# A decoder layer on eight cores: the front's weight pieces, matmuls and attention in another order

## The chip, the cores and the metric

The kernel runs on all 8 cores of one Trainium2 chip. Each core computes 64 of the 512 tokens and reads all weights; the cores exchange nothing. The metric is the device time of the slowest core in microseconds. Before the change it is 673.62 us, the median of 3 runs.

## The reference, cut to what matters

One layer: an input projection whose columns feed four groups, an output projection, a normalisation, a SwiGLU feed-forward of width 5632 and a second normalisation. All data is float32.

```python
(u_pool, c_a, c_g, d_q, d_k, d_v, i_q, i_k, i_w,
 n_q, n_ck, n_cv, n_sk, n_sv, n_wk, n_wv, n_g) = jnp.split(x @ w_in[l], IN_OFFSETS, axis=-1)
y_pool = _pool_mixer(u_pool, ...)                  # trailing means over 2/4/8/16, minus the token, mapped
y_conv = _conv_module(c_a, c_g, ...)               # a*sigmoid(gate), depthwise width 31, LN, silu, pointwise
y_dsa = _dsa_attention(d_q, d_k, d_v, i_q, i_k, i_w, ...)   # indexer scores, top 128 keys, softmax over them
y_nsa = _nsa_attention(n_q, n_ck, n_cv, n_sk, n_sv, n_wk, n_wv, n_g, ...)  # compressed + selected + window
mix = jnp.concatenate([y_pool, y_conv, y_dsa, y_nsa], axis=-1)
x = _layernorm(DN_ALPHA * x + mix @ w_out[l], ln1_g[l], ln1_b[l])
gate, up = jnp.split(x @ w_gate_up[l], 2, axis=-1)
x = _layernorm(DN_ALPHA * x + (jax.nn.silu(gate) * up) @ w_down[l], ln2_g[l], ln2_b[l])
```

The compressed branch flattens blocks of 32 tokens (31 of them, stride 16), multiplies them by a 4096 x 128 matrix each for keys and values, and goes through gelu and a second matrix.

## The kernel before, in words

**Pieces.** All weights, and the core's window of x, come from HBM as a stream of pieces, mostly 128 x 2048 float32 (1 MB), in the order of the table `STREAM`. SyncE (`sp`) issues one DMA a piece, in order, into a ring of raw slots. `raw` has 4 slots; `raw_late` has 5 that lie in the window of x (`xk`) and open when value pieces are used; `raw_last` (5), `raw_tail` and a slot in the tile of the probabilities open later. The table `GROWTH` says at which piece which slot joins and what must have happened ("window": a value piece is used; "keys", "probabilities", "values", "mixing": stages of the attention).

**Split.** A float32 piece is multiplied as two parts in a faster format. ScalarE copies the high part to `w_hi` (`high_through`, L951), then VectorE or, for the pieces named in `by_pool`, GpSimd subtracts to `w_lo` (`low_part`, L436), and TensorE multiplies. `w_hi` and `w_lo` have 3 slots: ScalarE's copy of a piece waits until the piece three earlier is used (`piece_used`). A raw slot is free once the low part is made. The pieces cmp and pw are not split; TensorE reads them in their raw slot.

**Kinds of pieces before the feed-forward.** x (4): the window of 512 tokens in 16 chunks of channels. `feature_slab` (L543 to L545): ikwg, dk, sk, wk, ck and cv, columns that all 512 tokens need, three matmuls of 512 columns a chunk, 48 a slab. `own_piece` (L558, L559): iq, dq, nq (and later gate, up), eight matmuls for the core's own tokens. `halo_piece` (L571 to L573): cg, ca, pool, twelve matmuls on 96 tokens. `value_piece` (L621 to L623): v, 48 matmuls of 384 columns. cmp (L800): the products of the compressed blocks, the piece being the stationary operand and 31 blocks the moving one. out: the output projection. pw: the pointwise map of the convolution.

**Order.** x with the slabs and iq, dq with v, nq, then cg and ca with the six attention tiles (`scores`, `add_distance`, `exponentials`, `normalise`, `turn`, `weigh`, one or two steps of them between pieces), then cmp with pool, then out with the rest of the pool, convolution and compressed branches. The top-keys search is 16 rounds of a maximum and a replacement on VectorE (L1200, L1201). The convolution's 8 products of 992 elements a partition are made by GpSimd (L521) and summed by VectorE (L1276). Every engine runs its own list in the order written out by hand, and waits on semaphores.

After the last out piece the rows are folded and normalised and turned for the feed-forward (gate, up and down pieces), which the change does not touch. Its pieces: 8 gate and up, 4 down a group, 11 groups.

## Time and profile before

| | |
|---|---|
| median of 3 runs | 673.62 us (671.11 to 675.85) |
| profiled execution | 671.4 us, span of its slowest core 669.6 us, of all cores 663.9 to 669.6 |
| TensorE, VectorE, ScalarE, GpSimd busy | 88%, 72%, 60%, 13% of the span |
| traffic of this core | 201.58 MB, mean 301 GB/s |
| granted TensorE clock | 0.969 of full on this core, 0.966 to 0.984 on all |

The profile is of one execution, on core 4. A busy share is a mean over stages with different limits, so the views below go by stretches. Matmul durations overlap; distances of starts tell the pace.

### The profile page before, as it was taken

How to read it: one execution, taken by the hardware profiler on the slowest of the kernel's cores; microseconds unless marked ns; L12 is line 12 of the kernel's file. 1: busy time of each engine (PE TensorE's matmuls, PEld its weight loads, DVE VectorE, ACT ScalarE, POOL GpSimd, SP SyncE). 2: the span in 40 equal slices, each digit the busy share in tenths (PEclk: the TensorE clock that was granted, in tenths of full speed). 3: DMA queues.
4: the chain of work that ended last, by engine and by line, in shares of the span. 5: the costliest groups of instructions: out<-in, count | busy, mean ns of one | idle time of the engine just before them, and what ended most of it. 6: DMA issues, size and time to landing. Idle time of an engine off the chain costs nothing.

```text
span 669.6 us, 6584 instructions; the slowest of 8 cores (663.9 to 669.6 us)
## 1 busy us (share of the span) xinstructions
PE 589.7 (88%) x2642; PEld 451.7 (67%) x2642; DVE 483.9 (72%) x385; ACT 405.1 (60%) x325; POOL 85.4 (13%) x40
## 2 busy tenths in 40 slices
PE   2999999999899888897999999999887877878795
PEld 1588868986688766475767677777665655656574
DVE  2615207968475697777979798999877877777796
ACT  3623423257641787566868788787766766666672
POOL 0442438500037001300000000000000000000000
PEclk9999999999886999889999999999989999999998
DMA  8984334889999999999999999999999999999990
GB/s 254 330 285 186 110 111 157 266 275 328 324 302 317 309 339 348 336 342 338 338 339 345 338 344 329 344 339 342 339 329 346 335 346 336 337 342 345 340 302 32
DMA packets 28637, 201.58 MB, mean 301 GB/s; under 512 B 3192, under 2 KB 3192, under 8 KB 4928
## 3 DMA queue, kind: packets, MB, share of 16 engines
q1 hardware_dynamic: 28384, 199.96, 88.6%
q0 software_dynamic: 224, 1.21, 0.5%
q8 instruction: 21, 0.34, 0.2%
q14 instruction: 8, 0.07, 0.0%
HBM read 200.63 MB, written 0.52 MB: 300 GB/s over the span
## 4 chain that ended last, share of the span: by engine, by line
PE 45%; DMA 28%; DVE 17%; ACT 7%; issue 2%; POOL 1%; DVEq 0%; SPq 0%; ACTq 0%
DVE w_lo L436 15%; DMA raw_late<-in_weights 10%; DMA raw_last<-in_weights 10%; DMA raw<-in_weights 8%; ACT w_hi L951 6%; PE psum L601 3%; PE psum L603 3%; PE psum L602 3%; PE psum L558 3%; PE psum L543 3%; PE psum L545 3%; PE psum L544 3%; PE psum L559 3%; PE psum L800 2%; PE psum L571 2%
## 5 line engine op out<-in xcount | busy, mean ns | idle before, releaser
L558 PE MATMUL psum<-w_hi,near 128*128 128x512 f32 x400 | 167.2, 418 | 35.1 <-DVE w_lo L436 32.8
L436 DVE TENSOR_TENSOR w_lo<-raw,w_hi 128x2048 fp32r<-128x2048 f32 (+1 forms) x53 | 121.9, 2308 | 55.3 <-ACT w_hi L951 55.0
L559 PE MATMUL psum<-w_lo,near 128*128 128x512 f32 x400 | 158.6, 396 | 0.0
L951 ACT CAST w_hi<-raw 128x2048 fp32r<-128x2048 f32 (+2 forms) x65 | 120.8, 1873 | 55.5 <-DMA raw<-in_weights 18.2
L436 DVE TENSOR_TENSOR w_lo<-raw_late,w_hi 128x2048 fp32r<-128x2048 f32 x57 | 130.1, 2289 | 30.3 <-ACT w_hi L951 29.9
L951 ACT CAST w_hi<-raw_late 128x2048 fp32r<-128x2048 f32 x58 | 110.4, 1909 | 44.9 <-DMA raw_late<-in_weights 21.1
L558 PEld LDWEIGHTS psum<-w_hi,near 128*128 128x128 f32 x400 | 75.8, 190 | 77.1 <-DVE w_lo L436 49.2
L436 DVE TENSOR_TENSOR w_lo<-raw_last,w_hi 128x2048 fp32r<-128x2048 f32 x46 | 104.6, 2288 | 16.9 <-ACT w_hi L951 16.9
L951 ACT CAST w_hi<-raw_last 128x2048 fp32r<-128x2048 f32 x46 | 87.4, 1909 | 32.5 <-DMA raw_last<-in_weights 16.2
L559 PEld LDWEIGHTS psum<-w_lo,near 128*128 128x128 f32 x400 | 76.3, 191 | 14.3 <-issue 0.2
L601 PE MATMUL psum<-w_hi,hidden 128*128 128x512 f32 x176 | 71.2, 404 | 9.3 <-DVE w_lo L436 9.3
L603 PE MATMUL psum<-w_hi,hidden 128*128 128x512 f32 x176 | 69.5, 395 | 0.0
L602 PE MATMUL psum<-w_lo,hidden 128*128 128x512 f32 x176 | 69.3, 394 | 0.0
L436 POOL TENSOR_TENSOR w_lo<-raw,w_hi 128x2048 fp32r<-128x2048 f32 (+1 forms) x12 | 51.4, 4305 | 50.6 <-ACT w_hi L951 50.6
L543 PE MATMUL psum<-xk,w_hi 128*128 128x512 f32 (+1 forms) x96 | 38.7, 403 | 14.7 <-DVE w_lo L436 14.6
L601 PEld LDWEIGHTS psum<-w_hi,hidden 128*128 128x128 f32 x176 | 33.5, 190 | 21.4 <-issue 13.4
L603 PEld LDWEIGHTS psum<-w_hi,hidden 128*128 128x128 f32 x176 | 33.5, 190 | 7.4
L544 PE MATMUL psum<-xk,w_hi 128*128 128x512 f32 (+1 forms) x96 | 38.3, 399 | 0.0
L545 PE MATMUL psum<-xk,w_lo 128*128 128x512 f32 (+1 forms) x96 | 38.2, 398 | 0.0
L602 PEld LDWEIGHTS psum<-w_lo,hidden 128*128 128x128 f32 x176 | 33.4, 190 | 6.4
L582 PE MATMUL psum<-w_hi,mix 128*128 128x512 f32 x64 | 27.4, 428 | 7.2 <-DVE w_lo L436 7.0
L543 PEld LDWEIGHTS psum<-xk,w_hi 128*128 128x128 f32 (+1 forms) x96 | 17.8, 186 | 20.6 <-DVE w_lo L436 15.1
(202 smaller groups left out, 713.0 us busy)
## 6 DMA issues: line engine op xcount, KB each, us to landing
raw<-in_weights SPq DMA_DIRECT2D x61, 1024.0 KB, 12.6
raw_late<-in_weights SPq DMA_DIRECT2D x60, 1024.0 KB, 19.1
raw_last<-in_weights SPq DMA_DIRECT2D x49, 1024.0 KB, 25.0
raw_tail<-in_weights SPq DMA_DIRECT2D x9, 1024.0 KB, 31.7
raw<-in_x SPq DMA_DIRECT2D x4, 1024.0 KB, 10.7
raw<-in_weights SPq DMA_DIRECT2D x4, 768.0 KB, 4.2
probs<-in_weights SPq DMA_DIRECT2D x2, 1024.0 KB, 9.5
raw<-in_weights SPq DMA_DIRECT2D x4, 256.0 KB, 26.2
```

What stands on the lines that cost most here:

```text
L436: engine.tensor_tensor(lo, raw_of(n), hi.bitcast(F32), ALU.subtract).then_inc(done, 1)
L543: nc.tensor.matmul(to, hi[:, cols], xk[:, 0, k, :], start=k == 0, stop=False)
L544: nc.tensor.matmul(to, hi[:, cols], xk[:, 1, k, :], start=False, stop=False)
L545: mm = nc.tensor.matmul(to, lo[:, cols], xk[:, 0, k, :], start=False, stop=k == KT - 1)
L558: nc.tensor.matmul(psum[:, bank, :], own[:, k, :], hi[:, cols], start=k == 0, stop=False)
L559: mm = nc.tensor.matmul(psum[:, bank, :], own[:, k, :], lo[:, cols], start=False, stop=k == last_k)
L571: nc.tensor.matmul(to, x_hi, hi[:, cols], start=k == 0, stop=False)
L582: nc.tensor.matmul(psum[:, 2 + b, :], mix[:, k, :], hi[:, cols], start=first, stop=False)
L601: nc.tensor.matmul(to, high, hi[:, cols], start=first and not below, stop=False)
L602: nc.tensor.matmul(to, high, lo[:, cols], start=False, stop=False)
L603: mm = nc.tensor.matmul(to, low, hi[:, cols], start=False, stop=last and below == 1)
L951: nc.scalar.copy(parts_of(at)[0], raw_of(at)).then_inc(hi_done, 1)
```

## The change

The stream before the feed-forward is put in another order, and each engine's list with it. x comes in 8 half pieces. ikwg, ck and cv are joined into four pieces ck (a quarter of the channels each), and dk, sk and wk into four pieces keys. Four rounds of x, ck, cg, ca and iq come first, then four rounds of keys, pool, nq and cmp, then pw, then v with dq, then out. Six accumulations run beside each other in six PSUM banks, each with a bank number of its own. The halo pieces read the window itself instead of copies. The ring begins with 5 raw slots (`raw_early`, given up at out 12) and has 6 in the window. GpSimd splits only v 0 to 2, dq 0 and 1 and gate 1.

```diff
-OUT_ORDER = [8, 9, 10, 11, 0, 1, 2, 3, 12, 13, 14, 15, 4, 5, 6, 7]
+OUT_ORDER = [0, 1, 2, 3, 4, 5, 6, 7, 12, 13, 14, 15, 8, 9, 10, 11]
-STREAM = [("x", 0), ("ikwg", 0), ("x", 1), ("x", 2), ("x", 3), ("dk", 0), ("iq", 0), ("sk", 0), ("iq", 1), ("wk", 0),
-          ("iq", 2), ("ck", 0), ("iq", 3), ("cv", 0), ("dq", 0), ("dq", 1), ("v", 0), ("dq", 2), ("v", 1), ("dq", 3),
-          ("v", 2), ("v", 3)] + quarters("nq") + quarters("cg") + quarters("ca") + \
-    [(_name, _i) for _i in range(4) for _name in ("cmp", "pool")] + \
-    [("out", k) for k in range(14)] + [("pw", 0)] + [("out", k) for k in range(14, KT)]
+STREAM = []
+for _i in range(4):
+    STREAM += [("x", 0), ("ck", 0), ("x", 1)] if _i == 0 else [("x", 2 * _i), ("x", 2 * _i + 1), ("ck", _i)]
+    STREAM += [("cg", _i), ("ca", _i), ("iq", _i)]
+for _i in range(4):
+    STREAM += [("keys", _i), ("pool", _i), ("nq", _i), ("cmp", _i)] if _i < 3 else \
+        [("nq", _i), ("cmp", _i), ("pool", _i), ("keys", _i)]
+STREAM += [("pw", 0)] + [(_name, _i) for _i in range(4) for _name in ("v", "dq")] + [("out", k) for k in range(KT)]
...
+GROWTH = [(AT["v", 0] + AHEAD, RAW_LATE, ("window", 0)), (AT["v", 0] + AHEAD + 1, RAW_LATE + 4, ("window", 0)),
+          (AT["v", 1] + AHEAD + 2, RAW_LATE + 1, ("window", 1)), (AT["v", 1] + AHEAD + 3, RAW_LATE + 5, ("window", 1)),
+          (AT["v", 2] + AHEAD + 4, RAW_LATE + 2, ("window", 2)), (AT["v", 3] + AHEAD + 5, RAW_LATE + 3, ("window", 3)),
```

The joined pieces are multiplied by `slabs`, 36 matmuls a piece (12 for each of three parts); the last keys piece is taken in three parts with small matmuls between. All four index logits use one bank, one after the other (`logits(j)` waits for the rectifier of the one before), and all six attention scores use one bank (`scores(t)` waits for `scored`). The products of the compressed blocks are turned over: the blocks are stationary (32 columns), the piece moves (128 columns), and the four quarters of the array's columns take turns, to be summed by a small matmul later:

```diff
+            def block_products(a):
...
+                for l in range(16):
+                    row, tile = 16 * (a % 2) + l, l % 4
+                    to = psum[CMP_BLOCK * tile:CMP_BLOCK * (tile + 1), BLOCK_BANK, (2 + kv) * P:(3 + kv) * P]
+                    mm = nc.tensor.matmul(to, blk[:, kv, row * CMP_BLOCK:(row + 1) * CMP_BLOCK],
+                                          raw_of(n)[:, l * P:(l + 1) * P], start=row < 4,
+                                          stop=row >= CMP_BLOCK - 4, tile_position=(0, CMP_BLOCK * tile))
```

The convolution's products go to VectorE, before each sum (`convolve`); the search is cut in two halves of 8 rounds with the convolution's scaling between them. TensorE's list in the value stage, whole:

```diff
+            value_piece(0)
+            pe.wait_ge(keys_out, 3)
+            fold_queries(1, QUERY_BANK)
+            conv_variance()
+            pe.wait_ge(mix_lo, 4)
+            own_quarter("dq", 0, DQ_BANK)
+            value_piece(1)
+            pointwise()
+            compressed_scores()
+            scores(0)
+            own_quarter("dq", 1, DQ_BANK)
+            scores(1)
+            value_piece(2)
+            turn_compressed()
+            scores(2)
+            own_quarter("dq", 2, DQ_BANK)
+            turn(0)
+            value_piece(3)
+            scores(3)
+            turn(1)
+            own_quarter("dq", 3, DQ_BANK)
```

In the out pieces, `weigh` of tiles 0 and 1 comes before out 0, tiles 2 and 3 around out 1 and 2, scores 4 and 5 after out 1 and out 3, and their `weigh` after out 4 and out 6.

ScalarE, where TensorE goes from v 0 to dq 1. Before, the copies of v 0, dq 2, v 1, dq 3 and v 2 (L951):

```order
L984 ACTIVATE probs<-psum 128x512 [waits logits_done] x4
L951 CAST w_hi<-raw 128x1536 [waits loaded0,piece_used]
L951 CAST w_hi<-raw 128x2048 [waits loaded1,piece_used]
L951 CAST w_hi<-raw 128x1536 [waits loaded2,piece_used]
L951 CAST w_hi<-raw 128x2048 [waits loaded3,piece_used]
L951 CAST w_hi<-raw 128x1536 [waits loaded0,piece_used]
L987 COPY q_rows<-psum 128x512 [waits piece_used]
```

After, the copies of v 1, dq 1 and v 2 (L1009); `conv` is the convolution's tile, `normed` comes from VectorE after half of the search:

```order
L1009 CAST w_hi<-raw 128x1536 [waits loaded3,piece_used]
L1016 ACTIVATE qT<-psum 128x64 [waits q_folded]
L1016 ACTIVATE qT<-psum 128x64 x3
L1105 ACT_TABLE_LOAD [waits ones_ready]
L1105 ACTIVATE conv_rstd<-psum,eps 128x64 [waits conv_var]
L1109 ACT_TABLE_LOAD
L1109 ACTIVATE conv<-conv,params 128x64 [waits normed]
L1109 ACTIVATE conv<-conv,params 128x64 x3
L1009 CAST w_hi<-raw_early 128x2048 [waits loaded4,piece_used]
L1114 ACTIVATE mix<-psum,params 128x64 [waits pw_done]
L1114 ACTIVATE mix<-psum,params 128x64 x3
L1009 CAST w_hi<-raw 128x1536 [waits loaded0,piece_used]
```

The copies stood next to each other; now the queries' scaling, the convolution's deviation, Silu and the bias stand between them.

VectorE around the index score (L1197 before, L1333 now). Before, the search follows the score at once:

```order
L1185 TENSOR_TENSOR blk<-psum,params 128x16x31 [waits piece_used]
L1185 TENSOR_TENSOR blk<-psum,params 128x16x31
L1197 TENSOR_TENSOR score<-psum,score 128x512 [waits score_done]
L1200 MAX top8<-score 128x8 [waits score_read]
L1201 MATCH_REPLACE score<-top8,score 128x512 [waits dve]
```

After, low parts (L453) of nq 2, nq 3, pool 3 and keys 3 and a quarter of the convolution stand around it:

```order
L453 TENSOR_TENSOR w_lo<-raw_early,w_hi 128x2048 [waits hi_done]
L1333 TENSOR_TENSOR score<-psum,score 128x512 [waits score_done]
L453 TENSOR_TENSOR w_lo<-raw,w_hi 128x2048 [waits hi_done]
L1251 TENSOR_TENSOR taps<-hT,params 128x992 [waits taps_used]
L1253 TENSOR_REDUCE conv<-taps 128x32 [waits taps_ready]
L1251 TENSOR_TENSOR taps<-hT,params 128x992 [waits taps_used]
L1253 TENSOR_REDUCE conv<-taps 128x32 [waits taps_ready]
L453 TENSOR_TENSOR w_lo<-raw,w_hi 128x2048 [waits hi_done]
L453 TENSOR_TENSOR w_lo<-raw_early,w_hi 128x1536 [waits hi_done]
L1338 COPY cmp_parts<-psum 128x256 [waits cmp_used]
```

The search moved behind the keys, and the convolution ahead of it.

SyncE, the DMAs of dq 3, out 0 and those after it. After the change, the first two rows are those of dq 3 and out 0:

```order
L485 DMA raw<-in_weights 128x2048 [waits lo_pool]
L485 DMA raw_early<-in_weights 128x2048 [waits lo_pool]
L485 DMA raw_late<-in_weights 128x2048 [waits piece_used] x2
L485 DMA raw<-in_weights 128x2048 [waits lo_pool]
L485 DMA raw<-in_weights 128x2048 [waits lo_vector]
L485 DMA raw_late<-in_weights 128x2048 [waits piece_used] x2
L485 DMA raw<-in_weights 128x2048 [waits lo_vector] x2
L485 DMA raw_late<-in_weights 128x2048 [waits piece_used]
```

Before, the window's slots (`raw_late`) open at nq 2:

```order
L473 DMA raw<-in_weights 128x1536 [waits lo_pool] x2
L473 DMA raw<-in_weights 128x2048 [waits lo_pool] x2
L473 DMA raw_late<-in_weights 128x2048 [waits piece_used] x3
L473 DMA raw<-in_weights 128x2048 [waits lo_pool]
L473 DMA raw_late<-in_weights 128x2048 [waits piece_used] x2
```

The opening moved from nq 2, the 25th piece, to out 1, the 51st.

## Rows read from the trace of the kernel before

**Rows 1.** Stretches: busy us of each engine, clock, DMA share, GB/s.

```profile
0.00:10.00 10.00, 0.00 (x0) 0.00 (x0) 1.85 (x1) 3.18 (x2) 0.44 (x6) 1.00 0.83 206
10.00:40.00 30.00, 25.30 (x98) 17.61 (x99) 14.19 (x7) 13.57 (x11) 10.62 (x12) 1.00 0.99 328
40.00:120.00 80.00, 79.87 (x367) 64.90 (x366) 32.18 (x50) 28.94 (x25) 41.25 (x10) 1.00 0.43 153
120.00:230.00 110.00, 106.29 (x565) 86.72 (x563) 73.94 (x93) 56.16 (x64) 24.54 (x10) 0.92 0.94 308
230.00:300.00 70.00, 60.19 (x243) 42.22 (x243) 55.77 (x54) 48.77 (x51) 8.53 (x3) 0.90 1.00 340
300.00:650.00 350.00, 306.67 (x1326) 231.12 (x1325) 292.86 (x161) 247.82 (x165) 0.00 (x0) 1.00 1.00 339
```

**Rows 2.** The chain that ended last: start, us, what.

```profile
287.06 0.79 PE psum L558
...
562.74 32.95 DMA raw_last<-in_weights
```

**Rows 3.** The page's DMA totals, and issues (KB each, us to landing).

```profile
HBM read 200.63 MB, written 0.52 MB: 300 GB/s over the span
...
raw<-in_weights SPq DMA_DIRECT2D x4, 768.0 KB, 4.2
```

**Rows 4.** Waits of the sync queue, 40 to 230 us: total, times, longest.

```profile
SPq L473 <- POOL w_lo L436: 54.1, 9, 13.5
SPq L473 <- DVE w_lo L436: 47.2, 14, 8.5
SPq L473 <- PE psum L800: 27.7, 4, 8.0
```

**Rows 5.** TensorE in order of time: start, us, what.

```profile
13.13 0.72 PE L543 MATMUL psum<-xk,w_hi 128*84 128x512 f32 x1 [13.13 <-DVE w_lo L436]
...
18.17 0.40 PE L543 MATMUL psum<-xk,w_hi 128*84 128x512 f32 x1
...
41.53 0.39 PE L543 MATMUL psum<-xk,w_hi 128*128 128x512 f32 x1
...
52.41 0.35 PE L641 MATMUL psum<-table,own_ikwg 84*128 84x84 f32 x2
...
133.02 0.42 PE L621 MATMUL psum<-w_hi,xk 128*128 128x384 f32 x1
...
141.43 1.88 PE L697 MATMUL psum<-kT,qT 128*128 128x512 f32 x4
...
191.16 3.65 PE L800 MATMUL psum<-blk,raw_late 128*128 128x31 f32 x32
```

**Rows 6.** The chain again, 90 to 260 us: four logits, value product, pointwise.

```profile
94.14 3.64 PE psum L667 x8
...
162.04 0.89 PE psum L715 x8
...
254.37 3.53 PE psum L765 x32
```

**Rows 7.** Groups by shape, 0 to 287 us: busy us, mean ns, idle before.

```profile
L436 POOL TENSOR_TENSOR w_lo<-raw,w_hi 128x2048 fp32r<-128x2048 f32 x8 | 37.6, 4704 | 36.1 <-ACT w_hi L951 36.1
...
L521 POOL TENSOR_TENSOR taps<-hT,params 128x992 f32<-128x992 f32 x8 | 19.0, 2410 | 69.9 <-ACT hT L1042 66.1 <-DVE conv L1276 3.7
...
L1276 DVE TENSOR_REDUCE conv<-taps 128x32 f32<-128x992 f32 x8 | 9.3, 1176 | 4.2 <-POOL taps L521 4.2
```

**Rows 8.** VectorE in order of time: two rounds of the search, low halves.

```profile
103.99 0.69 DVE L1200 MAX8 top<-score 128x8 f32<-128x512 f32 x1
...
105.50 0.69 DVE L1200 MAX8 top<-score 128x8 f32<-128x512 f32 x1
...
160.62 2.28 DVE L436 TENSOR_TENSOR w_lo<-raw_late,w_hi 128x2048 fp32r<-128x2048 f32 x1
...
174.57 2.29 DVE L436 TENSOR_TENSOR w_lo<-raw,w_hi 128x2048 fp32r<-128x2048 f32 x1 [0.76 <-ACT w_hi L951]
...
271.22 2.28 DVE L436 TENSOR_TENSOR w_lo<-raw_late,w_hi 128x2048 fp32r<-128x2048 f32 x1
```

More of the change, by code:

```diff
@@ L469, in _ @@
                     sp.wait_ge(cmp_used, STREAM[before][1] + 1)
+                elif before is not None and STREAM[before][0] == "pw":
+                    sp.wait_ge(pw_done, 1)
                 elif before is not None:
@@ new lines, in _ @@
+            pe.wait_ge(ikwg_out, 3)
+            slabs("keys", 0, W_KEYS, KEYS_PARTS)
+            pe.wait_ge(consts_loaded, 32)
+            turn_own_ikwg()
+            pe.wait_ge(iq_out, 1)
+            for h in range(IDX_HEADS):
+                cols = slice(h * OWN, (h + 1) * OWN)
+                mm = nc.tensor.matmul(psum[0:IDX_DIM, INDEX_BANK, cols], q_rows[:, 0, h * IDX_DIM:(h + 1) * IDX_DIM],
+                                      fold[:, 0:OWN], start=True, stop=True)
+            mm.then_inc(iq_folded, 1)
@@ new lines, in _ @@
+            turn_glu()
+            pe.wait_ge(sig_ready, 1)
+            halo_piece("pool", 0, POOL_BANK)
+            logits(0)
+            own_quarter("nq", 0, NQ_BANK)
+            pe.wait_ge(iwg_ready, 1)
+            pe.wait_ge(blk_cleared, 1)
+            block_products(0)
+            slabs("keys", 1, W_KEYS, KEYS_PARTS)
+            logits(1)
+            halo_piece("pool", 1, POOL_BANK)
+            logits(2)
+            own_quarter("nq", 1, NQ_BANK)
+            block_products(1)
+            logits(3)
@@ new lines, in _ @@
+            slabs("keys", 2, W_KEYS, KEYS_PARTS)
+            pe.wait_ge(idx_w_ready, IDX_PAIRS)
+            pe.wait_ge(relu_done, IDX_PAIRS)
+            for j in range(IDX_PAIRS):
+                mm = nc.tensor.matmul(psum[:, INDEX_BANK, :], idx_w[:, j, :], relu[:, j, :], start=j == 0,
+                                      stop=j == IDX_PAIRS - 1)
+            mm.then_inc(score_done, 1)
+            halo_piece("pool", 2, POOL_BANK)
+            own_quarter("nq", 2, NQ_BANK)
+            block_products(2)
@@ L861, in _ @@
+            weigh(5)
+            for e in range(7, KT):
                 out_piece(e)
@@ new lines, in _ @@
+            exponentials(3)
+            turned_out(1)
+            used(act, "v", 3)
+            for i in range(2):
+                nc.scalar.copy(v_nat[:, i, :], psum[:, V_BANKS[i], 0:W_V]).then_inc(v_out_scalar, 1)
+            used(act, "dq", 3)
+            nc.scalar.copy(q_rows[:, 0, :], psum[:, DQ_BANK, :]).then_inc(q_out, 1)
+            high_through(AT["out", 1])
+            turned_out(2)
+            queries(0, 2, QUERY_BANK)
+            head_high(MIX_NSA, PV_BANK[0], 3)
+            high_through(AT["out", 2])
@@ L1214, in over_channels, with pick_rounds @@
                 return row.unsqueeze(1).to_broadcast([P, 4, OWN])
+            def pick_rounds(first, last):
+                for r in range(first, last):
+                    link(nc.vector.max(out=top8[:, :], in_=score[:, :]))
+                    link(nc.vector.match_replace(out=score[:, :], in_to_replace=top8[:, :], in_values=score[:, :],
+                                                 imm_value=PICKED))
             def add_distance(t):
```

915 lines of the change are left out of this document (455 added, 460 removed).

## The prediction

> **What bounds the kernel now.** I read the stretches first, then the chain. From 300 to 650 us the 16 DMA engines are busy all the time at 339 GB/s while TensorE is busy 307 of 350 us [rows 1]; the chain of work that ended last waits there for one landing after another, 33 us each [rows 2]. So the second half runs at DMA pace, and the end comes when all bytes are in, plus the closing normalisation. The traffic ahead of the output is 201.06 MB: 201.58 in all (the table of the profile), less 0.52 written [rows 3]. At 339 GB/s that is 593.1 us. It is done at about 651.6 us: the stretches up to 300 us moved 2.06 + 9.84 + 12.24 + 33.88 + 23.80 = 81.8 MB (rate by length), and the other 119.2 MB take 351.6 us. The difference, 651.6 - 593.1 = 58.5 us, is DMA time lost ahead of 300 us: 10 x (1 - 206/339) = 3.9 us at the start, 1.0 in 10 to 40, 80 x (1 - 153/339) = 43.9 in 40 to 120, 10.1 in 120 to 230, none later. **The whole question is what this 58.5 becomes.**
>
> Why it is lost: in 40 to 120 us TensorE is busy 79.87 of 80 us at full clock [rows 1]. It multiplies slabs with 512 moving tokens, and the sync queue, with four raw slots, waits for VectorE's and GpSimd's low halves, which wait for TensorE to give back one of three split slots; TensorE's block products, which read a raw slot themselves, hold it as well [rows 4]. The front is bound by TensorE, and DMA idles for want of slots.
>
> **The change, part by part.** A sum of matmul durations overlaps; I use the distance of starts. A 512-column matmul costs 0.227 us (41.53 to 52.41 for 48); with a tenth for the change of operands an own piece of eight is 1.9 and a halo piece of twelve 2.8; a value piece of 48 8.4 (133.02 to 141.43, where the next begins); the first twelve matmuls at the lower clock took 5.04 us (13.13 to 18.17), 2.3 more than later ones [rows 5]. The traffic and nearly all matmuls are the same before and after, so reordering removes no TensorE work but the products'. It changes which bytes stand beside which work.
>
> Step A, four rounds of ck, cg, ca, iq. A round is 36 slab matmuls (8.2), two halo pieces (5.6) and an own piece (1.9): 15.7 us, for 1.05 MB of x, 0.70 of ck and 3.15 of the rest, 4.9 MB or 14.4 us of DMA. Here both are nearly full. The first two pieces together are 1.22 MB instead of 1.74, so TensorE starts at about 11 us, not 13.1. End: 11 + 2.3 + 62.8 + 0.9 for the tables' transfer, which comes between = 77 us. VectorE has some 11 us of low halves a round and hides below TensorE, as does ScalarE with about 9.
>
> Step B, keys, pool, nq and products. Work: keys 4 x 8.2, pool 4 x 2.8, nq 4 x 1.9, logits and score 7.3 (3.64 for four matmuls, twice) [rows 6], small folds and maps 6: 64.9 us, and the four products. A product was 32 records in 3.65 us, 0.11 each, with 31 moving columns [rows 5]; now it moves 128 columns against 32 stationary ones, in four strips of the array by turns. Serial, at the price of the 128-column value product (eight records 0.89) [rows 6], it is 3.55 us; four strips at once make it 0.9. No row shows strips; above, nothing lets it cost more than serial, below, not less than a quarter. I take 0.9, because the strips share neither columns nor PSUM partitions, and keep 3.55 for the range. By the Trainium skill, "TensorE: Matmul & The Clock Gate", Part 3: Packing small matmuls, three column strips of 32 ran 2.38 times as fast as one after the other; by that a product would take about 1.5 us, an estimate, and the sum below would be 0.6 us longer; no run here shows it yet.
> The convolution's products move from GpSimd (eight in 19.0 us) to VectorE; at the reduction's 1.18 us for 992 elements each, a channel block costs 4.9 us, 19.5 in all [rows 7]. It hides under TensorE's keys except once: after the score VectorE adds the score, splits nq 3, convolves, splits pool 3, 0.7 + 2.3 + 4.9 + 2.3 = 10.2 us, while TensorE has only pool 2, nq 2, a product, nq 3 and a product, 8.4. Wait 1.8; about 1.1 more where keys 1 and keys 2 wait for ScalarE's copy behind a rectifier (the logits now share one bank). B is 64.9 + 3.6 + 2.9 = 71.4: it ends at 148.4 us. With serial products it is 4 x 2.65 - 2.9 = 7.7 longer, since the waits then vanish.
>
> Step C, values with dq. Value pieces 33.6, dq 7.6, the pointwise product 3.5 [rows 6], four scores 3.6, small ones 4.0: 52.3. The search for the top keys, 16 rounds at 1.52 (103.99 to 105.50), 24.3 us [rows 8], hides under v 0 and v 1, whose low halves GpSimd makes; it starts about when v 0 does. What is left sticking out: its end, two passes over the score, the affine lows and one distance pass come some 2.4 us after dq 1, and the second score waits for that (one bank for all scores). Also 0.3 at v 3. C is 55: it ends at 203.4 us.
>
> Step D, output pieces with what is left of attention. VectorE is through with out 0's low half about 0.8 us after dq 3. From there two of the six tiles, the turns and the copies of heads stand between the pieces on ScalarE and VectorE, each waiting for the other and for TensorE. The nearest rows are today's steps of that kind: low halves start at 160.62 and, three pieces later, at 174.57, which is 4.65 us a piece instead of 2.29 [rows 8]. Five pieces at 4.65: the low half of out 5 is ready at 203.4 + 0.8 + 23.3 = 227.5 us.
>
> **Why out 5.** Slots decide when DMA runs. Five raw slots serve until v 0 is used; then six come, but the early one goes. dq 1's slot is needed for out 0, whose issue so waits behind ScalarE's Silu, its copy of dq 1 and GpSimd's 4.7 us [rows 7]; that is about 170 us. Through out 0 there are 46.4 MB, 136.9 us of DMA: with 5 us to land, 38 us are lost by then. From out 10 on nearly each issue waits for the low half ten or eleven pieces earlier, gate 0 for that of out 5. Gate 0 goes out at 227.5 and lands 5 us later (768 KB took 4.2 in the stretch where the queue ran empty [rows 3]): 232.5. Through gate 0 there are 61.5 MB of the stream and 2.1 of tables, x rows and instructions, 187.6 us at 339 GB/s. Lost: 44.9. After it slots come every 2.3 to 3 us, under the 3.1 that a piece takes, five more slots open, and nothing more is lost. Out 15's low half is ready after ten more at 2.29 and 3 us of head copies, at about 253.5; the normalisation takes 15.8 more (ready today by 271.22, where gate 0's low half begins [rows 8], gate 0's matmuls begin at 287.06 [rows 2]); at 270 the ring holds fewer pieces than it has slots, so DMA goes on.
> 58.5 - 44.9 = 13.6 us saved, less 0.6 for the slower rates that accompany small transfers: 13. Span 669.6 - 13 = 656.6; the profiled execution took 671.4, 1.8 over its span; the median of the runs is 673.62, 2.2 above that. I forecast **660.5 us**.
>
> **The rivals.**
> (1) Products in strips run one after the other. 7.7 us later everywhere: 668. For it: no row shows two matmuls in the array at once. Against: the strips share nothing.
> (2) The front is bound by TensorE in any order, so the idle DMA time is only moved: what is won in A comes back in C and D, and nothing is gained, 673.6. For it: 79.87 of 80 us busy, and by my own sum DMA has already lost 38 us when out 0 is issued. Against: in 120 to 300 us TensorE is not full today (166.5 of 180 us busy, part of it at a lower clock), and by 77 us DMA can have moved some 24 MB in A (72 us at 339 GB/s), where now it is about 18 (11.9 by 40 us, then 37 us at 153).
> (3) **Slower:** the search is not covered. v 2 needs GpSimd's low half, which follows dq 1's, which follows Silu, which follows half of the search; the scores wait for all of it. If TensorE stands through the search and does v 2 and v 3 only after it, the 24.3 us stick out instead of 2.4, all later steps come 21.9 us later, and the time is 682. It decides from 13 us uncovered (no gain), and from 20 it is slower by 1%. Against it: v 0, dq 0 and v 1 are 18.7 us and need nothing of the search. For it: GpSimd stretches when VectorE works beside it (4.7 us a piece on the mean), and an in-order queue passes each lateness on.
> (4) The output pieces go at 2.29 us instead of 4.65: out 5 is 11.8 us sooner, 649. Against it: rows 8.
>
> **How the numbers follow.** Forecast 0.42, rival 1 0.18, rival 2 0.14, rival 3 0.15, rival 4 0.11. The range 648 to 676 leaves out most of rival 3 and little else. A measurement of this kernel can tell 1% (about 6.7 us). Faster by over 1% (below 666.9): 0.42 + 0.11 + half of rival 1 (668 with its spread) = 0.62. Slower by over 1% (above 680.4): 0.14, rival 3. Within: 0.24.
>
> **What would show it.** Right: DMA near full until 60 us, where now it moves 153 GB/s from 40 on; TensorE busy without gaps until about 148; the product rows near 0.9 us for 32 records; gate 0 issued near 228 us; then no idle DMA. The steps A to D end at 77, 148.4, 203.4 and 227.5. Wrong: if the last stall of DMA lies at another piece than gate 0, if TensorE waits more than 5 us in C, or if ScalarE's queue holds copies back behind an Exp or a Silu whose input comes late. A lower granted clock in A to C would add to TensorE's sum directly; today it is 1.00 up to 120 us [rows 1].

## The result, and the profile after

The changed kernel takes 681.16 us (median of 6 runs, 678.06 to 693.69) where the kernel before takes 673.02 on the same chip. The ratio is 1.0113, 95% interval 1.0078 to 1.0148: **slower by 1.1%**, where 660.5 us and a gain were forecast. One of the six runs (693.69 us) was in a slower state, in which cores 6 and 7 had a granted clock of 0.932, and the ratio leaves it out. The profiled execution took 683.1 us with a span of 681.3 on core 3; the spans of the cores go from 665.2 to 681.3, where before they lay within 6 us.

The stretches of the changed kernel, cut as in [rows 1] (busy us of each engine, clock, DMA share, GB/s), and two more cuts:

```profile
0.00:10.00 10.00, 0.00 (x0) 0.00 (x0) 1.23 (x1) 3.04 (x3) 0.58 (x7) 1.00 0.78 184
10.00:40.00 30.00, 27.03 (x106) 19.86 (x107) 18.13 (x10) 14.43 (x11) 6.04 (x6) 1.00 0.90 300
40.00:120.00 80.00, 73.28 (x336) 52.82 (x335) 45.37 (x36) 36.61 (x34) 4.83 (x4) 0.96 0.83 269
120.00:230.00 110.00, 98.01 (x571) 82.85 (x571) 75.40 (x123) 46.68 (x65) 20.16 (x6) 0.94 0.63 209
230.00:300.00 70.00, 61.82 (x243) 44.03 (x243) 51.58 (x50) 44.20 (x41) 8.24 (x4) 0.88 0.95 319
300.00:650.00 350.00, 300.93 (x1294) 226.18 (x1293) 287.42 (x153) 244.82 (x159) 0.00 (x0) 0.99 1.00 338
...
160.00:180.00 20.00, 20.00 (x120) 19.65 (x120) 19.14 (x40) 8.48 (x14) 8.69 (x3) 1.00 0.00 1
...
190.00:200.00 10.00, 4.34 (x14) 4.34 (x15) 5.29 (x14) 8.33 (x12) 3.42 (x1) 0.58 0.99 283
```

Behind 300 us nothing changed: 338 GB/s against 339, DMA full. In 40 to 120 us the new order moves 269 GB/s where the old one moved 153, as intended. In 120 to 230 us it moves 209 where the old one moved 308, and for 20 us it moves nothing. TensorE, busy 79.87 and 106.29 us in these two stretches of [rows 1], is now busy 73.28 and 98.01.

A number that sums this up on any chip is what a core has moved by 300 us, the GB/s of that stretch times 0.3, as a mean over the cores: **82.3 MB before, 80.0 after**. A megabyte is 2.9 us at 340 GB/s, so the 2.4 MB are 6.9 us; the mean span of the eight cores grew by 6.7 us (667.0 to 673.7), the metric, which is the slowest core, by 8.1. As time lost to DMA (300 us less the bytes at 340 GB/s) it is 57.9 us before and 64.9 after, a mean over the cores; by the same working the profiled cores have 59.1 and 71.5 (the prediction, at 339 GB/s, had 58.5). The forecast was 44.9, that is 86.5 MB.

Where DMA stands still, by the waits of the sync queue in 40 to 230 us (total, times, longest), beside [rows 4]:

```profile
SPq L485 <- DVE w_lo L453: 95.5, 25, 10.1
SPq L485 <- PE psum L716: 36.9, 1, 36.9
SPq L485 <- PE psum L662: 26.0, 4, 9.5
SPq L485 <- POOL w_lo L453: 6.9, 1, 6.9
```

The second row is new, one wait of 36.9 us for L716, the pointwise product. Around it, the queue's issues, then TensorE and ScalarE (start, us, engine, what, in brackets the wait):

```profile
146.59 0.33 SPq L485 DMA_DIRECT2D raw_early<-in_weights  x1
183.85 2.88 SPq L485 DMA_DIRECT2D raw<-in_weights  x4
```

```profile
183.86 0.93 ACT L1114 ACTIVATE mix<-psum,params 128x64 fp32r<-128x64 f32 x4 [7.13 <-PE psum L716]
190.64 1.47 ACT L1009 CAST w_hi<-raw 128x1536 fp32r<-128x1536 f32 x1 [5.85 <-DMA raw<-in_weights]
```

Before, the pointwise weights, pw, came into a slot that no later piece took. The change put them into the ordinary ring, in raw slot 0. They need no split, but they stay until TensorE has multiplied by them. Their other factor, Silu's result, was there at 174.9 us; TensorE came to the product at 180.14, behind v 1. The next piece that takes slot 0 is v 2, and the queue issues in order: behind v 2 stand dq 2, v 3, dq 3 and all the out pieces. v 2 lands at 190.6, GpSimd has its low half at 195.6, and TensorE waits for it, the first row here (waits of TensorE in 160 to 300 us):

```profile
PE psum L635 <- POOL w_lo L453: 6.3, 1, 6.3
PE psum L596 <- DVE w_lo L453: 3.0, 5, 1.1
PE psum L739 <- DVE probs L1293: 2.9, 1, 2.9
PE psum L750 <- issue: 2.8, 1, 2.8
```

Both transfers stand in the chain of work that ended last, the wait for v 2 as its second row here; the first is ck 2, a piece of the first stage (start, us):

```profile
33.66 15.66 DMA raw_early<-in_weights
183.85 6.71 DMA raw<-in_weights
```

So in step A there is a second loss. TensorE in 8 to 87 us, all its waits:

```profile
12.28 0.72 PE L549 MATMUL psum<-xk,w_hi 128*84 128x512 f32 x1 [12.28 <-DVE w_lo L453]
31.29 0.47 PE L549 MATMUL psum<-xk,w_hi 128*84 128x512 f32 x1 [0.69 <-DVE w_lo L453]
52.39 0.72 PE L549 MATMUL psum<-xk,w_hi 128*84 128x512 f32 x1 [5.14 <-DVE w_lo L453]
71.83 0.47 PE L549 MATMUL psum<-xk,w_hi 128*84 128x512 f32 x1 [0.70 <-DVE w_lo L453]
```

It waits 5.14 us for ck 2, and behind a long wait the granted clock is low: 0.66 on the mean in 50 to 60 us and 0.58 in 190 to 200, so part of each stretch ran at 1.2 instead of 2.4 GHz. In 30 to 50 us DMA gave 293 GB/s at a share of 0.96, not 339. Cores 2 and 6 waited 1.90 and 1.10 us for ck 2, the others 3.9 to 5.1, and have the two shortest spans, 667.8 and 665.2 us. That step A sets the cores apart fits this, but it was not tried.

### The profile page after: what moved, and what is told of

It reads as the page before. It is cut to its first block, busy times and chain, and to the rows that moved or that the text cites. A ratio compares the mean times of both kernels' runs of the same rounds, so it can differ in the third digit from the quotient of the medians.

```text
span 681.3 us, 6627 instructions; the slowest of 8 cores (665.2 to 681.3 us)
## 1 busy us (share of the span) xinstructions
PE 583.7 (86%) x2646; PEld 444.0 (65%) x2646; DVE 502.7 (74%) x406; ACT 404.3 (59%) x330; POOL 39.9 (6%) x27
## 4 chain that ended last, share of the span: by engine, by line
PE 38%; DMA 34%; DVE 17%; ACT 7%; issue 2%; POOL 1%; SPq 0%; DVEq 0%; ACTq 0%
DMA raw_last<-in_weights 20%; DVE w_lo L453 14%; DMA raw_late<-in_weights 10%; ACT w_hi L1009 7%; PE psum L549 3%; PE psum L550 3%; PE psum L551 3%; PE psum L615 3%; PE psum L572 2%; PE psum L617 2%; PE psum L616 2%; DMA raw_early<-in_weights 2%; DMA raw<-in_weights 2%; PE psum L573 2%; PE psum L635 2%
## 5 line engine op out<-in xcount | busy, mean ns | idle before, releaser
L572 PE MATMUL psum<-w_hi,own 128*128 128x512 f32 x400 | 168.5, 421 | 42.2 <-DVE w_lo L453 40.8
L453 DVE TENSOR_TENSOR w_lo<-raw,w_hi 128x2048 fp32r<-128x2048 f32 (+2 forms) x64 | 142.4, 2233 | 63.9 <-ACT w_hi L1009 63.8
L1009 ACT CAST w_hi<-raw 128x2048 fp32r<-128x2048 f32 (+2 forms) x68 | 125.2, 1844 | 78.9 <-DMA raw<-in_weights 40.6
L453 DVE TENSOR_TENSOR w_lo<-raw_late,w_hi 128x2048 fp32r<-128x2048 f32 x60 | 137.4, 2297 | 33.0 <-ACT w_hi L1009 32.7
L573 PE MATMUL psum<-w_lo,own 128*128 128x512 f32 x400 | 160.0, 400 | 0.0
L1009 ACT CAST w_hi<-raw_late 128x2048 fp32r<-128x2048 f32 x61 | 116.3, 1910 | 51.1 <-DMA raw_late<-in_weights 27.2
L572 PEld LDWEIGHTS psum<-w_hi,own 128*128 128x128 f32 x400 | 76.8, 192 | 84.1 <-DVE w_lo L453 51.9
L453 DVE TENSOR_TENSOR w_lo<-raw_last,w_hi 128x2048 fp32r<-128x2048 f32 x41 | 93.3, 2289 | 19.3 <-ACT w_hi L1009 19.2
L1009 ACT CAST w_hi<-raw_last 128x2048 fp32r<-128x2048 f32 x41 | 77.7, 1908 | 28.7 <-DMA raw_last<-in_weights 25.4
L573 PEld LDWEIGHTS psum<-w_lo,own 128*128 128x128 f32 x400 | 77.1, 193 | 14.8 <-issue 0.5
L549 PE MATMUL psum<-xk,w_hi 128*128 128x512 f32 (+1 forms) x84 | 35.7, 425 | 19.7 <-DVE w_lo L453 19.7
L615 PEld LDWEIGHTS psum<-w_hi,hidden 128*128 128x128 f32 x176 | 33.1, 188 | 20.4 <-issue 10.6
L550 PE MATMUL psum<-xk,w_hi 128*128 128x512 f32 (+1 forms) x84 | 35.0, 417 | 0.0
L549 PEld LDWEIGHTS psum<-xk,w_hi 128*128 128x128 f32 (+1 forms) x84 | 16.4, 195 | 26.6 <-DVE w_lo L453 22.0
L635 PE MATMUL psum<-w_hi,xk 128*128 128x384 f32 x64 | 23.0, 359 | 6.7 <-POOL w_lo L453 6.3
```

What stands on the lines that cost most here:

```text
L453: engine.tensor_tensor(lo, raw_of(n), hi.bitcast(F32), ALU.subtract).then_inc(done, 1)
L549: nc.tensor.matmul(to, hi[:, cols], xk[:, 0, k, :], start=k == 0, stop=False)
L550: nc.tensor.matmul(to, hi[:, cols], xk[:, 1, k, :], start=False, stop=False)
L572: nc.tensor.matmul(psum[:, bank, :], own[:, k, :], hi[:, cols], start=k == 0, stop=False)
L573: mm = nc.tensor.matmul(psum[:, bank, :], own[:, k, :], lo[:, cols], start=False, stop=k == last_k)
L615: nc.tensor.matmul(to, high, hi[:, cols], start=first and not below, stop=False)
```

## The experiments

Each ratio is to the kernel before, run beside it. Each group ran on another chip, and chips differ: before took 680.7 us in the first two groups, 681.8 in the third and 671 in the last two, and DMA in 300 to 600 us ran at 335 to 338 GB/s in the first three (mean of the cores) and at 339 to 341 in the others. So a difference between two groups is less sure than one within a group. "MB" is the mean core's traffic by 300 us.

| kernel | ratio (95%) | MB |
|---|---|---|
| first: e1 pw in its own slot | 1.0105 (1.0064 to 1.0145) | 80.7 |
| e2 same, wait kept | 1.0146 (1.0103 to 1.0189) | 78.4 |
| e3 as e1, strips in runs | 1.0135 (1.0096 to 1.0173) | 79.9 |
| e4 as e1, dq 1 copied first | 1.0110 (1.0071 to 1.0149) | 79.3 |
| second: a0 changed kernel again | 1.0104 (1.0050 to 1.0157) | 79.6 |
| a1 as e1, tables behind x 5 | 1.0062 (1.0037 to 1.0086) | 80.7 |
| a2 as e1, values copied first | 1.0031 (1.0004 to 1.0058) | 81.9 |
| a3 both | 1.0018 (0.9987 to 1.0049) | 81.7 |
| third: b1 as a3, tables behind x 7 | 0.9935 (0.9906 to 0.9965) | 82.5 |
| b2 as b1, slot in the fold's input | 0.9899 (0.9870 to 0.9928) | 83.9 |
| b3 as a3, low keys left out | 0.9881 (0.9819 to 0.9942) | 84.5 |
| b4 as b2, early slot too | 0.9854 (0.9781 to 0.9927) | 85.8 |
| fourth: c1 as b4, wait for the pointwise product put back | 1.0025 (1.0010 to 1.0041) | 82.1 |
| c2 changed kernel, tables behind x 7 | 1.0089 (1.0058 to 1.0120) | 81.6 |
| c3 as b4, half of the search left out | 0.9885 (0.9850 to 0.9921) | 85.8 |
| c4 as b4, window's slots first | 0.9908 (0.9878 to 0.9938) | 85.3 |
| fifth: d1 = b4, again | 0.9876 (0.9845 to 0.9906) | 86.3 |
| d2 = c4, again | 0.9900 (0.9873 to 0.9927) | 85.2 |

### The pointwise weights' slot: e1 and e2

```diff
+RAW_PW = RAW_LAST + LAST_SLOTS
-    _s = _free.pop(0)
+    _s = RAW_PW if STREAM[_n][0] == "pw" else _free.pop(0)
+                if STREAM[n][0] == "pw":
+                    sp.wait_ge(score_done, 1)
```

> The changed kernel, but the pointwise weights (piece pw) no longer pass through raw slot 0: they get a slot of their own in the tile of the probabilities, which is free once the index score is done (the sync queue waits for that before it loads pw). Theory 'pw blocks the queue': v 2, dq 2, v 3 and dq 3 are issued between 147 and 170 us instead of from 183.85 us on, v 2's low half is ready by about 190 instead of 195.6, TensorE's wait for it (6.3 us) falls below 1, the stretch 160 to 180 no longer has DMA share 0, and the time falls by 10 to 16 us, to 665 to 671. Rival 'search and Silu set the stage' (out 0 needs dq 1's slot, freed at 181.4, hardly before 183.85): the later pieces start no earlier and the time stays within 3 us of 681. Rival 'five slots are too few in the keys stage': also no change, since the idle time of 100 to 160 us is untouched.

e2 adds `sp.wait_ge(pw_done, 1)` ahead of v 2.

> As the kernel with pw in its own slot, with its slot table, but the sync queue still waits for the pointwise product before it issues v 2: the wait alone, without the shared slot. Theory 'it is the wait of the in-order queue': DMA share 0 in 160 to 180 us again, nothing issued between about 147 and 184 us, and a time of 678 to 684. Rival 'it is which slot follows which': as fast as the kernel without the wait, 665 to 671.

e2's trace stands still again, 1 GB/s in 160 to 180 us. Of e1's expectation half came; its trace, core 3:

```profile
160.00:180.00 20.00, 20.00 (x124) 19.65 (x122) 19.11 (x41) 7.88 (x13) 8.57 (x3) 1.00 0.37 129
180.00:220.00 40.00, 34.94 (x188) 29.96 (x186) 26.88 (x54) 19.02 (x29) 4.67 (x3) 0.96 0.91 290
220.00:260.00 40.00, 34.93 (x164) 26.86 (x163) 29.76 (x28) 28.29 (x29) 1.18 (x2) 0.95 0.77 257
```

TensorE's wait for v 2 fell from 6.3 to 0.7 us and all that follows came 9.5 us earlier (out 0's low half at 212.25 instead of 221.75). Step C, from the first matmul of v 0 to the last of dq 3, in the changed kernel and in e1, core 3 of both:

```profile
159.75 0.42 PE L635 MATMUL psum<-w_hi,xk 128*128 128x384 f32 x1
222.75 0.39 PE L573 MATMUL psum<-w_lo,own 128*128 128x512 f32 x1
```

```profile
158.72 0.42 PE L639 MATMUL psum<-w_hi,xk 128*128 128x384 f32 x1
213.25 0.39 PE L577 MATMUL psum<-w_lo,own 128*128 128x512 f32 x1
```

With 0.23 us for the last matmul that is 63.2 and 54.8 us. Over all cores it is 59.6 to 63.1 in e2 (mean 61.6) and 54.8 in seven cores of e1, 56.3 in the eighth. DMA moved 129 GB/s instead of 1 in 160 to 180 us. But in 220 to 260 us the cores of e1 moved 246 to 267 GB/s and those of e2, on the same chip, 299 to 343: most of what was won ahead was idle time there. My expectation of 10 to 16 us, taken from the idle time of DMA, missed: against the changed kernel nothing can be told (1.0105 and 1.0104), against the same slots with the wait it is 0.4%, 3 us, with overlapping intervals. Here 36.9 us of a standing queue and 6.6 us of TensorE cost hardly anything that can be measured.

### Two details of the stage: e3 and e4

```diff
-                    row, tile = 16 * (a % 2) + l, l % 4
+                    row, tile = 16 * (a % 2) + l, l // 4
```

> As the kernel with pw in its own slot, but the block products take their strip of the array in runs of four records (l // 4) instead of by turns (l % 4): same matmuls, same sums, but neighbours share a strip. Theory 'the products ran side by side' (1.08 us for 32 records instead of 3.65): a product takes 2.5 to 3.6 us, the four products 6 to 10 us more, and the time is 3 to 8 us above the kernel with pw in its own slot. Rival 'narrow matmuls are short by themselves whatever the order': product rows stay near 1.1 us and the time is the same within 2 us.

A product in e1, then in e3:

```profile
120.00 1.08 PE L666 MATMUL psum<-raw,blk 128*32 128x128 f32 x32
```

```profile
121.11 2.46 PE L666 MATMUL psum<-raw,blk 128*32 128x128 f32 x32
```

By turns, neighbouring matmuls run side by side; in runs fewer of them do. The four products cost 5.5 us more of TensorE and the kernel 0.3%, 2 us of 680 (2.7 between the medians), less than the 3 to 8 expected and with overlapping intervals.

```diff
-            high_through(AT["v", 1])
+            high_through(AT["dq", 1])
             queries(1, 1, QUERY_BANK)
```

> As the kernel with pw in its own slot, and ScalarE makes the high copy of dq 1 ahead of the queries, the square root and Silu instead of behind them. With pw out of the way the queue's next wait should be for dq 1's low half (out 0 takes its slot). Theory 'out 0 waits for dq 1': GpSimd's low half of dq 1 ends at about 175 instead of 181.4, out 0 is issued 5 to 7 us earlier, and the time is 3 to 6 us below the kernel with pw in its own slot: 660 to 667. Rival 'the stage is bound by TensorE and the search, DMA idle only moves': same time within 2 us.

Out 0 did go out 6 us earlier (174 instead of 180.4 us), and the kernel gained nothing. GpSimd now makes dq 1's low half while VectorE normalises the convolution. VectorE, then GpSimd, in e4:

```profile
171.59 2.19 DVE L1365 TENSOR_TENSOR conv<-conv,conv_rstd 128x256 f32<-128x256 f32 x1
...
185.83 2.67 DVE L1368 TENSOR_SCALAR score<-score 128x512 f32<-128x512 f32 x1
```

```profile
168.88 4.62 POOL L457 TENSOR_TENSOR w_lo<-raw,w_hi 128x2048 fp32r<-128x2048 f32 x1 [4.53 <-ACT w_hi L1013]
184.78 3.44 POOL L457 TENSOR_TENSOR w_lo<-raw_early,w_hi 128x1536 fp32r<-128x1536 f32 x1 [11.29 <-ACT w_hi L1013]
```

The two VectorE instructions take 0.42 and 0.43 us in e1; here they end with GpSimd's. The search ended later and TensorE waited 5.2 us for the second score instead of 1.2.

### Step A and the output stage: a0 to a3

> The changed kernel as it is, on the same chip as the kernels that follow, so that each is compared with it and with the kernel before. The first measurement gave 1.0113 times the kernel before; both theories expect 1.007 to 1.017 here.

```diff
-                if i == 1:
+                if i == 2:
                     nc.gpsimd.dma_start(table[:, :], tables).then_inc(consts_loaded, 16)
```

> The kernel with pw in its own slot, and GpSimd issues the transfer of the tables and parameters (1.2 MB, 3.6 us of DMA) behind its copies for x 5 instead of behind those for x 3. Theory 'step A is short of DMA': the 1.2 MB stand in front of ck 2 now, TensorE's wait for ck 2 (5.1 us at 52 us) falls to 1 or 2 us and its clock stays at 1.00 in 50 to 60 us (0.66 now, some 3 us of matmul time), so step A ends 5 to 8 us earlier and the time is 4 to 8 us below the kernel with pw in its own slot, a ratio to the kernel before of 0.998 to 1.005 where that one had 1.0105. Rival 'the wait for ck 2 comes from its slot, not from the bytes': same wait, same time within 2 us. A third way: the tables come too late for keys 0 and the block operands, and TensorE waits there (near 90 us) as long as it gained.

> The kernel with pw in its own slot, with the output stage in another order: both engines copy the values out of PSUM as soon as v 3 is through, ahead of the fourth exponential and distance pass, and TensorE turns the last tile behind out 5 instead of ahead of it. Two waits of TensorE in the output stage (2.8 us ahead of the first weighing, 2.85 us ahead of the last turn, and the lower clock behind it) should go. Theory 'every microsecond of TensorE ahead of gate 0 is paid at the end': 4 to 6 us below the kernel with pw in its own slot, a ratio of 1.001 to 1.005. Rival 'the slots and not TensorE set the pace there': the waits go and the queue's issues move by less than 2 us, same ratio as before, 1.0105.

In a2 the two blocks that copy `v_nat` stand ahead of `exponentials(3)` and `add_distance(3)`, and `turn(5)` behind `out_piece(5)`. a3 has both edits.

> pw in its own slot, the tables later and the values copied first, all three. If the gains add, 9 to 14 us below the kernel with pw in its own slot alone: a ratio to the kernel before of 0.990 to 0.997, so faster than both. If the idle time of DMA only moves to the next place, as rival 2 of the prediction has it, no better than the better of the two parts.

a1 gained 0.4% (the intervals overlap; 1.0062, where 0.998 to 1.005 was expected) and a2 0.7%, as expected; together they gave little more than a2, not the 0.990 to 0.997 of gains that add. The trace of a3 says why: the wait for ck 2 shrank, and one for ck 3 took its place.

```profile
49.01 0.46 PE L553 MATMUL psum<-xk,w_hi 128*84 128x512 f32 x1 [0.84 <-DVE w_lo L457]
69.30 0.56 PE L553 MATMUL psum<-xk,w_hi 128*84 128x512 f32 x1 [4.35 <-DVE w_lo L457]
```

### Bytes, slots and TensorE's work: b1 to b4

```diff
-                if i == 1:
+                if i == 3:
-            low_through(AT["iq", 3])
+            low_through(AT["keys", 0])
             ve.wait_ge(consts_loaded, 32)
```

> The three edits before (pw in its own slot, values copied first, last turn behind out 5), and the tables' transfer moved further, behind x 7, with the low half of keys 0 made before the block operands that need the tables. Moved behind x 5 only, the wait for ck 2 went but a wait of 4.35 us for ck 3 came (69.3 us). Theory 'step A is bound by bytes': the wait for ck 3 falls below 1.5 us, A ends 3 to 5 us earlier, 2 to 4 us less time than with the tables behind x 5: ratio to the kernel before 0.996 to 1.000. Rival 'each wait taken away in A appears at the next x or ck, whatever the bytes': TensorE waits as long as before and the ratio stays at 1.002.

```diff
+          (AT["v", 3] + AHEAD + 6, RAW_FOLD, ("window", 3)),
+            if s == RAW_FOLD:
+                return fold_in[:, 0:WORDS[n]]
```

> As the kernel with the tables behind x 7, with one more raw slot in the tile of the fold's input, open from the last value piece to gate 0. Theory 'slots decide when DMA runs in the output stage' (DMA share 0.73 and 0.79 in 230 to 250 us): one more piece, 3.1 us of DMA, is moved ahead of gate 0, and the time falls by about 3 us: ratio 0.991 to 0.996. Rival 'TensorE alone decides, idle DMA time moves': the same time within 1.5 us, and the idle time appears just behind.

b3 leaves out the matmul with `lo` for keys 0 to 2; no byte less is moved.

> The kernel with pw in its own slot, tables behind x 5 and values copied first, and the 36 matmuls with the low halves of the weights of keys 0 to 2 left out (the output is a little less exact for it): 8.2 us less work on TensorE, in the stretch from 90 to 140 us where DMA is idle a third of the time; no byte less. Theory 'ahead of gate 0 every microsecond of TensorE is paid, and DMA's idle time follows from it': 6 to 9 us below the kernel without this edit, a ratio of 0.989 to 0.994. Rival 'the queue's slots and the helpers set the pace': less than 3 us.

```diff
-_free, _last, _uses = list(range(RAW_SLOTS + 1)), {}, {}
+_free, _last, _uses = list(range(RAW_SLOTS + 1)) + [RAW_PW], {}, {}
+    if _n > AT["pool", 0] and _free[0] == RAW_PW:
+        _free.pop(0)
```

> As the kernel with the slot in the fold's input, and a sixth raw slot in the first stage, in the tile of the probabilities, for pieces up to pool 0. Theory 'A is short of DMA time and loses 2 us of it for want of a slot' (share 0.80 in 20 to 30 us): TensorE's waits in A fall by 1 to 2 us and the time with them. Rival 'A is bound by the rate alone': same time as with five slots there, within 1.5 us.

b3 is the cleanest price: 8.2 us less work of TensorE, in a stretch where DMA idles, made the kernel 1.4% or 9 us faster than a3 (on another chip, both by their ratio). b1 gained 0.8% against a3, more than forecast (again on another chip), b2 0.36%, near the 0.46% that one more piece of 3.1 us is worth, and b4 0.45%. b4's interval is wide; the same kernel has 0.9876 in d1, by which its slot gave about half of that, so b4's gain alone is not shown. With b1 the new order is faster than the kernel before for the first time.

### What the wait, the search and the slots are worth in the mended kernel: c1 to c4, d1, d2

> The kernel with all edits so far (pw in its own slot, tables behind x 7, values copied first, slots in the fold's input and in the probabilities; ratio 0.9854), with the wait for the pointwise product put back ahead of v 2 in the sync queue, nothing else. In the unmended kernel that wait cost 0.41% (1.0146 against 1.0105), less than its 6.3 us of TensorE and 28 us of idle DMA suggest. Theory 'it costs what TensorE loses by it': v 2 lands late, TensorE waits 5 to 7 us for it, and the time is 5 to 9 us more, a ratio of 0.993 to 0.999. Rival 'its idle time is swallowed by what is late anyway': less than 3 us, a ratio below 0.990.

> The changed kernel with one edit alone: the tables' transfer behind x 7 and the low half of keys 0 ahead of the block operands; the pointwise weights still pass through raw slot 0. It prices the part of the miss that lies in step A, which ended at 87.6 us instead of 77. Theory 'every microsecond of TensorE ahead of gate 0 is paid': the waits in A fall by 4 to 6 us and the lower clock behind them goes, 5 to 8 us less than the changed kernel (ratio 1.0104 to 1.0113): 0.999 to 1.004. Rival 'the wait for the pointwise product hides it': v 2 waits for the product, whose time follows TensorE, so if the search and not TensorE decides when it comes, the gain is under 2 us.

> The kernel with all edits so far, and 8 of the 16 rounds of the search for the top keys left out (fewer keys are picked, so the output is not the reference's): 12.2 us less on VectorE between 160 and 185 us. Rival 3 of the prediction put the slower result on a search that is not covered. Theory 'the search is covered': TensorE waits 1.2 us for it now and gains no more than that, the time falls by 0 to 2 us, a ratio of 0.982 to 0.986. Rival 3: 5 us or more less, a ratio below 0.978.

> The kernel with all edits so far, and the slots that the used x pieces leave are taken one piece earlier each: out 0 and out 1 take the two of window 0 (free at about 168 us), and out 2 the slot of dq 1 (free at about 181). In the kernel before this edit DMA has a share of 0.28 and 0.36 in 160 to 180 us, and 0.97 or more from 180 on, so what is lost there is not made up later. Theory 'behind 180 us DMA is now the bound': two pieces move into the gap, 5 to 6 us less lost, the time 4 to 6 us less, a ratio of 0.977 to 0.980. Rival 'TensorE is still the bound ahead of gate 0': DMA's idle time appears again in 200 to 260 us and the time is the same within 1.5 us.

```diff
-AHEAD = RAW_SLOTS + 1 + SPLIT_SLOTS + 1
+AHEAD = RAW_SLOTS + SPLIT_SLOTS + 1
```

> The kernel with all edits (pw in its own slot, tables behind x 7, values copied first, slots in the fold's input and in the probabilities) once more, with five rounds, since its first interval was wide (0.978 to 0.993) and chips differ in the pace at which DMA runs behind 300 us. Theory: the mean core has moved 85.8 MB by 300 us where the kernel before moved 82.3, 3.5 MB or 10.3 us at 340 GB/s, so a ratio of 0.984 to 0.989. Rival: the first ratio was the luck of one chip, and it lies at 0.992 or above, as the kernel with the window's slots first did on another chip.

> The kernel with the slots of the used x pieces taken one piece earlier, beside the one without that edit, on the same chip. Its trace moved 85.3 MB by 300 us against 85.8. Theory 'TensorE is still the bound ahead of gate 0': within 2 us of the other. Rival 'DMA is the bound behind 180 us': 4 to 6 us below it.

The wait for the pointwise product, put back into the mended kernel, costs 1.5%, 10 us (1.0025 against 0.9876 on another chip; on its own chip c3 and c4, without the wait, have 0.9885 and 0.9908), more than I expected of either theory; TensorE waits for v 2, in c1:

```profile
PE psum L650 <- POOL w_lo L466: 6.7, 1, 6.7
```

Step C takes 60.2 to 63.4 us on its cores (mean 61.5), where it takes 54.8 on every core of d1. So TensorE loses 6.7 us there, as it lost 6.6 in e2. Behind it DMA is full here, in c1 as in d1 (343 and 342 GB/s in 220 to 260 us), and nothing gives the lost transfers back; that this is why 6.7 us cost 10 here and 3 there is my reading, no run tried it. With 8 of the 16 rounds of the search left out (so that the output is no longer the reference's) the time is what it was (0.9885 against 0.9876), not the 0.982 to 0.986 expected and far from rival 3's 0.978. The window's slots taken earlier fill the gap of 160 to 170 us (share 0.92, in b4 0.28), and the idle time appears in 180 to 190 (0.50) and 230 to 240 (0.84); side by side, d2 is not faster than d1. Slots given earlier do not help, then, as long as TensorE frees them at the same pace. c2 has 1.0089 where the changed kernel has 1.0104 and 1.0113, within the intervals and short of the 0.999 to 1.004 expected, though its 81.6 MB suggest 5 us; whether v 2's wait hides them or the interval does isn't settled.

d1, the best version, is **1.2% faster than the kernel before** (663.28 us against 671.50). It has two raw slots more than the changed kernel (b2, b4); without them, b1 is 0.65% faster. What two more slots would give the old order was not tried. In d1 step A ends at 80.5 us and v 0 begins at 152.59, 7.1 and 7.2 us earlier than in the changed kernel. Its stretches, beside which the changed kernel has 292, 230, 1, 265, 323 and 322 GB/s:

```profile
10.00:90.00 80.00, 75.44 (x326) 56.12 (x326) 51.38 (x33) 42.65 (x33) 14.21 (x10) 1.00 0.98 310
90.00:160.00 70.00, 67.84 (x414) 50.77 (x413) 50.19 (x56) 29.49 (x34) 11.81 (x3) 1.00 0.76 248
160.00:180.00 20.00, 19.87 (x125) 18.36 (x123) 19.11 (x42) 9.96 (x18) 5.52 (x2) 1.00 0.32 104
180.00:220.00 40.00, 36.95 (x199) 31.57 (x200) 25.69 (x48) 22.44 (x36) 3.36 (x2) 1.00 0.98 311
220.00:260.00 40.00, 33.85 (x146) 24.05 (x145) 34.39 (x28) 31.33 (x25) 5.29 (x3) 1.00 1.00 342
260.00:300.00 40.00, 32.69 (x124) 22.11 (x123) 30.28 (x28) 23.05 (x18) 2.96 (x2) 0.91 1.00 342
```

## Why the prediction was wrong, point by point

The prediction's frame held in the main: the mean core's time follows the DMA time lost ahead of 300 us. The change was to cut it from 58.5 to 44.9 us; it raised it to 64.9 (from 57.9, as a mean over the cores). The kernel d1 moved 86.3 MB by 300 us, where the forecast needed 86.5. Even so it gained 8.2 us and not 13: the mean span fell by 9.8 us against the first trace of the kernel before, but d1's cores lie further apart (652.3 to 662.1), and the slowest counts. So a gain was to be had by the order, about half of it without the two further slots (b1), and two of the prediction's steps were read wrong. Gate 0 was to go out at 227.5 us and went out at 249.64 on core 3 (out 5's low half was made from 247.32 on), 22.1 us late:

- **Step A, forecast to end at 77 us, ended at 87.6: 10.6 us.** (The first matmul of keys 0 begins at 87.63.) The term "4.9 MB or 14.4 us of DMA", at 339 GB/s, was mis-sized. d1 shows the rate with the DMA engines nearly never idle: 310 GB/s at a share of 0.98, so 15.8 us a round, as long as TensorE's 15.7, with no room for the 1.2 MB of tables between. I had charged the tables 0.9 us. 6.5 us are waits (0.69, 5.14 and 0.70), 1.3 the start and 2.8 the lower clock in the round behind the long wait (18.7 us instead of 16.0). With the tables behind x 7 and a sixth slot d1 has no wait over 0.70 us here and ends the step at 80.5: 7.1 of the 10.6 us are won back.
- **Step B, forecast 71.4 us, took 72.1** (87.6 to 159.75). Right, the products with it: 1.08 us for 32 records where 0.9 was taken and 3.65 stood in [rows 5]; the waits were 2.2 us (0.88 and 1.29) of the 2.9 forecast. Rival 1 is excluded: its serial product, 3.55 us, is more than three times the 1.08, and already e3's order costs 2.46. By the Trainium skill, "TensorE: Matmul & The Clock Gate", Part 3: Packing small matmuls, three column strips ran 2.38 times as fast as one after the other. The trace has four strips and shorter matmuls, and goes further: 1.08 us against the 1.5 estimated from that figure.
- **Step C, forecast 55 us, took 63.2** (159.75 to 223). This is the step that failed in kind. "Five raw slots serve until v 0 is used" is true of the table, but I took each slot as free once its low half is made. One of them held pw, which has none. "dq 1's slot is needed for out 0, ... about 170 us" looked at the wrong slot; the queue stood at v 2, four pieces earlier. 6.3 us are TensorE's wait; behind it, at the lower clock, v 2 took 11.35 us instead of 8.4. Without the shared slot the step takes 54.8 us, in e1 as in d1: the rest of its sum held as a total, and the search was covered (TensorE waited 1.2 us for it). The prediction's own sign of being wrong, a wait of TensorE over 5 us in C, came true.
- **Step D, forecast 24.1 us, took 26.6.** The 2.8 us that TensorE stood for the copies of the values were not in the sum. A wait of 2.9 us for the last turn was not either, but ends at 250.45, behind the low half of out 5. a2 took both out for 0.7%.
- "After it nothing more is lost" held for the mean core, which lost 0.8 us between 260 and 300; the slowest, core 3, lost 2.1 (322 GB/s).

**The rivals.** Rival 2, the front is bound by TensorE and idle DMA time only moves, was the nearest: e1, e4 and d2 gave DMA work earlier and gained little or nothing, and b3 changed TensorE's work alone and moved the time (in e3 as well, but not clear of noise). But it forecast no change, and the new order added 9 us to what TensorE idles by 300 us (28.6 before, 37.7 after, mean of the cores) while it took 10 us of products away. (This measure alone does not give the time: d1 is faster than the kernel before with 32.7.) Rival 3 named the time (682) with the wrong cause, which is luck: in the mended kernel c3 shows that the search is covered, and in the changed one TensorE waited 1.2 us for it. The condition that I gave it, TensorE standing through the search, never held.

## What to carry to other kernels

With an in-order queue and a ring, write down for each piece what frees its slot, and look for the one whose release is not that of its neighbours: everything behind its successor waits with it. Do not price a stall by the idle time that it makes: look first at what the bound engine loses, and then at whether a later stage has slack to give it back. The same wait cost TensorE 6.6 and 6.7 us in step C of two kernels, and the kernels 0.4% (not clear of noise) and 1.5%. In a stage where two resources are both "nearly full", take the rate from rows of that stage's own transfers, and keep side transfers out of it. And count the slots: where a new order takes more buffers, part of its gain may be theirs, and the old order with as many is the one to compare with.
